# One of the four S5 input maps moved from GpSimd to VectorE, ahead of the key means

**Profile.** How to read it: one execution, slowest core, us unless ns; L and a number is a source line. 1 busy time by engine, 2 the same in 40 slices (tenths; PEclk the granted TensorE clock), 3 DMA queues, 4 the chain that set the end, 5 groups by cost and what they waited for, 6 DMA issues and landing times.

```text
span 247.2 us, 8622 instructions; the slowest of 8 cores (241.7 to 247.2 us)
## 1 busy us (share of the span) xinstructions
PE 212.2 (86%) x3384; PEld 184.7 (75%) x3384; DVE 142.9 (58%) x324; ACT 99.8 (40%) x220; POOL 82.1 (33%) x98
## 2 busy tenths in 40 slices
PE   6576999999899683999998876696999998998992
PEld 6576999998899572888873666686887876877750
DVE  0598996993599962998998120145344344344441
ACT  1792859289854128330430300064133233223331
POOL 1264277889898878146260000000000000000000
PEclk9979999999999866799999999686788888888887
DMA  5999996979968999929669999999899999990001
GB/s 124 260 319 309 316 341 242 323 148 202 340 210 259 289 302 308 337 99 321 186 219 303 309 324 341 296 341 311 321 316 308 310 325 291 324 318 13 5 0 42
DMA packets 19495, 63.35 MB, mean 256 GB/s; under 512 B 2304, under 2 KB 3456, under 8 KB 19200
## 3 DMA queue, kind: packets, MB, share of 16 engines
q1 hardware_dynamic: 18880, 62.02, 80.1%
q10 hardware_dynamic: 576, 0.79, 1.3%
HBM read 61.59 MB, written 1.21 MB: 254 GB/s over the span
## 4 chain that ended last, share of the span: by engine, by line
PE 62%; DVE 18%; issue 10%; ACT 4%; DMA 3%; DVEq 0%; SPq 0%; ACTq 0%
PE ps L1081 21%; PE ps L1299 9%; PE ps L1091 7%; PE ps L1019 7%; PE ps L1005 5%; DMA xraw<-x_seq 3%; PE ps L1143 2%; PE ps L1183 2%; DVE sq L704 1%; PE ps L1065 1%; DVE tmpn L703 1%; DVE wul L712 1%; PE ps L1226 1%; DVE red L849 1%; PE ps L1291 1%
## 5 line engine op out<-in xcount | busy, mean ns | idle before, releaser
L1081 PEld LDWEIGHTS ps<-z,raw 128*64 128x64 f32 x1408 | 56.1, 157 | 16.6 <-issue 16.2
L1081 PE MATMUL ps<-z,raw 128*64 128x66 f32 x1408 | 55.8, 243 | 4.9 <-issue 4.1
L682 ACT ACTIVATE cv<-ut,cols 128x64 f32<-128x64 f32 x44 | 17.0, 432 | 37.1 <-DVE ut L976 36.9
L1299 PE MATMUL ps<-raw,act 128*64 128x512 f32 x88 | 29.6, 704 | 1.2 <-issue 0.5
L1019 PE MATMUL ps<-x,wuh 128*128 128x264 f32 (+1 forms) x128 | 20.5, 299 | 5.9 <-DVE x L709 4.0
L985 DVE SCALAR_TENSOR_TENSOR cv<-ut,cols,cv 128x64 f32<-128x64 f32 x88 | 21.2, 281 | 6.2 <-ACT cv L682 5.1
L976 DVE TENSOR_TENSOR ut<-ps,nv 128x132 f32<-128x132 f32 x22 | 6.5, 295 | 31.1 <-PE ps L1081 30.9
L1019 PEld LDWEIGHTS ps<-x,wuh 128*128 128x128 f32 x128 | 17.9, 198 | 7.1 <-issue 7.1
L1081 PE MATMUL ps<-xw,raw 128*64 128x66 f32 x576 | 19.1, 223 | 0.2 <-issue 0.2
L1081 PEld LDWEIGHTS ps<-xw,raw 128*64 128x64 f32 x576 | 17.8, 137 | 1.8 <-issue 1.6
L1143 PE MATMUL ps<-vh,x 128*128 128x256 f32 x80 | 15.3, 285 | 0.0
(11 more groups left out here) (226 smaller groups left out, 397.0 us busy)
## 6 DMA issues: line engine op xcount, KB each, us to landing
raw<-w_stream SPq DMA_DIRECT2D x100, 512.0 KB, 6.7
xraw<-x_seq SPq DMA_DIRECT2D x8, 265.0 KB, 8.8
wur<-w_u SPq DMA_DIRECT2D x8, 256.0 KB, 9.2
kr<-w_kv SPq DMA_DIRECT2D x1, 1024.0 KB, 15.7
vr<-w_kv SPq DMA_DIRECT2D x1, 1024.0 KB, 18.4
u_turn<-u_s SPq DMA_DIRECT2D x1, 928.0 KB, 5.7
uc<-u_turn SPq DMA_DIRECT2D x8, 116.0 KB, 4.8
bt<-scan_bt SPq DMA_DIRECT2D x1, 512.0 KB, 3.6
```

Of the source, the lines that this page charges most:

```text
L682: act.activation(cv[f % 2][:, part], ut[f % 2][:, part, 0:OWN], ACT.Identity, bias=cols[:, C_CB + t:C_CB + t + 1], scale=cols[:, C_CW + t: ...
L1081: ins = pe.matmul(out[part], w_[:, k, part], x[:, k, :], start=k == 0, stop=k == KD - 1)
L1299: ins = pe.matmul(ps[PARTS[half], DOWN_BANK, :], hidden[:, k, :], w_[:, half * D // 2:(half + 1) * D // 2], start=False, stop=k == KF - 1, ...
```

**Old kernel.**

| | before |
|---|---|
| measured, median of 3 runs | 248.02 us (247.12 to 249.86) |
| profiled execution | 248.73 us |
| its span, slowest core (of 241.7 to 247.2) | 247.2 us |
| granted clock of that core, mean | 0.884 |
| TensorE busy | 212.2 us (86%) |
| VectorE busy | 142.9 us (58%) |
| ScalarE busy | 99.8 us (40%) |
| GpSimd busy | 82.1 us (33%) |
| chain that ended last | TensorE 62%, VectorE 18%, issue 10%, ScalarE 4%, DMA 3% |

**Reference program.**

```python
q = rmsnorm(q.reshape(b, l, SB_HEADS, SB_HEAD_DIM), q_norm_g)
k = rmsnorm(k.reshape(b, l, SB_HEADS, SB_HEAD_DIM), k_norm_g)
attn = stick_breaking_attention(q, k, v)
...
abar_re = mag * jnp.cos(lam_im * step)
abar_im = mag * jnp.sin(lam_im * step)
...
bu_re = jnp.einsum('blgh,gph->blgp', u, bbar_re)
bu_im = jnp.einsum('blgh,gph->blgp', u, bbar_im)
# scan of x_t = abar * x_(t-1) + bu_t, complex
y = (jnp.einsum('blgp,ghp->blgh', xr, c_re)
     - jnp.einsum('blgp,ghp->blgh', xi, c_im) + d_skip * u)
...
mixed = (jax.nn.sigmoid(gate_a) * (attn @ w_attn_proj)
         + jax.nn.sigmoid(gate_s) * (ssm @ w_ssm_proj))
h = h + mixed @ w_o
xn = rmsnorm(h, norm2_g)
up = causal_dwconv(xn @ w_up, conv_w, conv_b)
gate_f, val_f = jnp.split(up, 2, axis=-1)
h = h + (jax.nn.silu(gate_f) * val_f) @ w_down
```

**Modification.** VectorE forms map 1 with six operations of its own, after the keys and the angle tables and ahead of the key means. It waits for `xw_set`, for the input B, and for `u_out`, since the scratch for the cross terms, `red`, lies over `u_s`. GpSimd's loop leaves map 1 out, so `g_set` reaches 3 instead of 4. TensorE's transposes of map 1 wait for the new semaphore `g_dve`, and so does ScalarE before it writes `w_dec`, which lies in `red`.

```diff
--- before.py
+++ after.py
@@ -283,7 +283,7 @@
             "kvh_set", "kvl_set", "k_ps", "k_set", "rv_ps", "rv_set", "v_ps", "v_set"))
         q_set, qsq_set, ksq_set, kss_ps, kss_v, kr_a, kn_set, qn_set = (sem(n) for n in (
             "q_set", "qsq_set", "ksq_set", "kss_ps", "kss_v", "kr_a", "kn_set", "qn_set"))
-        gate_set = sem("gate_set")
+        gate_set, g_dve = sem("gate_set"), sem("g_dve")
         g_set, g_t, win_set, cpad_set, dmat_set = (sem(n) for n in ("g_set", "g_t", "win_set", "cpad_set", "dmat_set"))
         st_ps, st_read, bu_ps, bu_read, pool_scan, scan_pool, scan_dve, y_ps, yg_set = (sem(n) for n in (
             "st_ps", "st_read", "bu_ps", "bu_read", "pool_scan", "scan_pool", "scan_dve", "y_ps", "yg_set"))
@@ -450,7 +450,7 @@
             tt(xw[:], xres[:], cols[:, C_G1:C_G1 + KD].unsqueeze(2).broadcast_to([P, KD, W]), ALU.mult)
             pool.tensor_tensor(xw[:], xw[:], rb[:, PRE:L].unsqueeze(1).broadcast_to([P, KD, W]), ALU.mult)\
                 .then_inc(xw_set, 1)
-            for r in range(1, KS):
+            for r in range(2, KS):
                 input_map(r)
 
             pool.wait_ge(v_ps, KT)
@@ -611,6 +611,7 @@
             v_out(3)
 
             act.wait_ge(u_out, 16)
+            act.wait_ge(g_dve, 1)
             for i in range(PAIRS):
                 ins = act.activation(w_dec[:, i, :], const[:, K_CI:K_CI + NC], ACT.Exp, scale=s(S_LST8)[:, i:i + 1])
             ins.then_inc(tab_sin, 1)
@@ -812,6 +813,26 @@
                 ins.then_inc(k_set, 1)
             less_whole(1)
 
+            dve.wait_ge(xw_set, 1)
+            dve.wait_ge(b_in, 16)
+            dve.wait_ge(u_out, 16)
+            shape = [P, RP, T8, GH]
+            powers = [pw[:, c, :, pair_cols(1)].rearrange("p n r -> p r n").unsqueeze(3).broadcast_to(shape)
+                      for c in range(2)]
+            inputs = [braw[:, c, pair_cols(1), :].unsqueeze(2).broadcast_to(shape) for c in range(2)]
+            maps = [g_in[:, 1, c] for c in range(2)]
+            cross = red[:].rearrange("p a b r c -> p (a b r c)")[:, 0:RP * T8 * GH]\
+                .rearrange("p (r n h) -> p r n h", n=T8, h=GH)
+            for c, op in enumerate((ALU.subtract, ALU.add)):
+                dve.tensor_tensor(maps[c], powers[0], inputs[c], ALU.mult)
+                link(dve.tensor_tensor(cross, powers[1], inputs[1 - c], ALU.mult))
+                ins = dve.tensor_tensor(maps[c], maps[c], cross, op)
+                if c:
+                    ins.then_inc(g_dve, 1)
+                    dve.wait_ge(g_dve, 1)
+                else:
+                    link(ins)
+
             dve.wait_ge(kss_ps, 1)
             for t, c0, c1, bank, col in KSS_CUTS:
                 ins = dve.tensor_scalar((acc, nv)[t][:, c0:c1], ps[:, bank, col:col + c1 - c0], EPS, None, ALU.add)
@@ -1040,7 +1061,10 @@
             def turn_map(n):
 
                 r, c = divmod(n, 2)
-                pe.wait_ge(g_set, r + 1)
+                if r == 1:
+                    pe.wait_ge(g_dve, 1)
+                else:
+                    pe.wait_ge(g_set, max(r, 1))
                 pe.wait_ge(const_in, 16)
                 if n == 0:
                     pe.wait_ge(rv_set, 1)
```

**Effect.** Change in run time: +3.1%.

The changed kernel took 256.19 us (median of 4 runs, 255.07 to 257.45) against 248.47 us for the kernel before beside it: ratio 1.031, 95% interval 1.024 to 1.039. It is slower by 7.7 us. Some executions of every kernel here fall into a slower state, in which the cores of one die show a lower granted clock; they are left out of every ratio and time that follows.

What follows compares the result with a forecast made beforehand. The prediction took the chain of waits where the change acts to run through VectorE. A delay of 5.3 us plus 2 for the clock, minus 2.0 and 3.7, gave +1.6 us: 249.8 us, range 247.0 to 253.2.

Steps and rivals of the forecast that it cites:

- The chain up to the squared q: VectorE's six operations ahead of the key means take 8.4 us, so means and squared q come 5.3 us late.
- The clock: TensorE's values and gates after its wait of over 6 us: a lowered clock adds 2 us.
- The gain: At TensorE's scores: q ready near 83 us saves 2.0 us of waiting, scores at full clock save 3.7 us.

**Why the prediction was wrong.**

The forecast was 249.8 us, with at most 253.2; the kernel took 256.19 us against 248.47, ratio 1.031 (1.024 to 1.039).

**Main cause.** VectorE's six operations take 9.55 us (9.3 to 9.6 over the cores) and stand ahead of work that TensorE needs next in its own fixed order. The key means start late on VectorE, ScalarE squares q behind their roots, and TensorE waits for the squared q 7.2 to 7.5 us instead of 0.9. With the same six operations moved behind the refined q, that wait was 0.9 us on every core and the ratio 1.003 (0.997 to 1.009); they took 5.0 us there, since GpSimd was done. With them moved only six instructions later than in the change, behind the key means, the squared q was in time, but TensorE waited 5.9 us (slowest core) for the next thing it needs, ScalarE's copy of the second half of the first map. ScalarE makes that copy behind the root of the q means, and VectorE adds epsilon to those means only behind the six operations and the first key root. The ratio was 1.027 (1.021 to 1.033).

**The chain up to the squared q: right in kind, short by 1.2 us.** I put the six operations at 8.4 us and the squared q 5.3 us late. They took 9.3 to 9.6 us, and the squared q came 6.5 us late (medians 67.1 and 73.6). GpSimd beside them was indeed the reason that they are long: with GpSimd held back until they were done they took 4.28 us, TensorE's wait fell to 1.2 to 2.4 us, and the ratio to 1.011 (0.999 to 1.023). The Trainium skill (SBUF — State Buffer, section "Who interferes with whom") says that a VectorE instruction with two SBUF inputs contends with a GpSimd instruction that reads SBUF, for a pair of ports under an exclusive lock. The traces agree that the two slow each other: on the slowest core 1.41 to 1.78 us each beside GpSimd, 0.69 us alone.

**The clock: it came as forecast.** I put 2 us on the low clock after the long wait, a round figure without a sum behind it, so that its size fits is in part luck. Between TensorE's product on the squared q and the gates the delay grew by 2.0 us (from 6.5 to 8.5), and on one core the value products ran at a granted clock of 0.50 for 4.8 us behind the wait.

**The gain: the step that failed.** I took off 2.0 us for TensorE's wait for q and 3.7 us for scores at the full clock without a gap, 5.7 us in all; 0.7 us came, as the delay fell only from 8.5 us at the gates to 7.8 when the scores were done. q was ready near 83 us as forecast (83.0, median) and the wait for it did go, since that was 8 to 10 us ahead of TensorE. (The 2.0 us were those of the slowest core before; the median core had waited 1.3 us, and two cores not at all.) But the scores still took 8.0 us in the median core (7.1 before). TensorE's gap between the first mask products grew from 1.6 to 2.9 us, and behind it the 16 remaining score rows took 3.2 to 3.5 us on five of the eight cores, at a granted clock of 0.59 on the slowest, and 1.96 us on the other three; before, too, they were slow on five cores (3.3 to 3.7 us) and took 1.96 us on three.

I had read that gap as a companion of the wait. It belongs to the weight stream: it stands at the same instruction on every core, and with the weight queue of the kernel before held back until q was ready, and nothing else changed, it was gone on all cores, the scores took 3.4 us on six of them, and they were done 3.2 us earlier. So scores near the 3.7 us that the forecast left them are possible, but only without the gap, and the change does not take it away. The wait for q had partly covered it. With GpSimd relieved of the map, nothing given to VectorE and map 2 used twice, q was ready at 79.3 instead of 84.3 us, and the ratio was 0.998 (0.990 to 1.005): the wait had no worth of its own. With GpSimd forming all its maps again and VectorE's six operations kept, the ratio was 1.027 (1.013 to 1.042), as for the change within the intervals. The sum without the gain is 5.3 + 2 = 7.3 us. Measured are 6.5 + 2.0 = 8.5 us at the gates, 7.8 us when the scores were done, 6.3 us in the time of the two profiled executions, and 7.7 us between the medians of all runs.

The Trainium skill (Runtime: NRT & Kernel Launch, section "Instruction fetch mechanics") says that instructions are fetched in blocks of 256 over the engine's own DMA queue while the block before is executed. The trace agrees with the block: from the gap among the gates to the gap between the mask products there are 117 gate products, 4 score products and 2 mask products, each with a weight load, 246 instructions without the waits and marks between them. The slowest core of the changed kernel has 14 such gaps of over 0.25 us through the whole kernel, with no engine or transfer named as what ended them, and they lie 123 to 132 products apart, or two or three times that. That the gaps are late instructions is inferred from these distances; that the weight stream makes them is what the run with the held queue shows. The page calls the cost of a block boundary mostly hidden; if these gaps are the boundaries, the one between the mask products costs 1.2 to 3.9 us beside the weight stream, and the measurement decides.

**What was left out: the weight stream.** The last values are late, and with them the weight queue, which goes on 8.5 us later than before (82.3 instead of 73.8 us). Holding the queue of the kernel before back for 11 us, 2.6 us longer than the change does, cost 1.4% (0.6 to 2.2) although the scan was done 2.5 us earlier. So a part of the 7.7 us can come over the stream. It is not needed for a loss of this size, though: with the six operations moved six instructions later the queue went on at 73.9 us, and the ratio was still 1.027. In the change both delays have the same origin, TensorE's wait, and how its loss divides between them was not separated.

**What to carry to other kernels.**

Before work is put into an engine's idle time, list what the other engines' fixed orders need from behind it: here 9.55 us of work went into 4.24 us of idle time, and two results on the way, the squared q and ScalarE's copy of a map, not the refined q at the end, were what TensorE needed first. The same work behind the refined q was free within 1%, and took only 5.0 us there. Count the idle slot against the length that the operations have beside their neighbour on the other engine, not alone. And count as a gain only a wait that nothing lies under: the relief moved q by 5 us and the time by nothing.

**What the runs showed of the hardware that was not expected.**

- In the kernel before TensorE stood still at fixed instructions, once among the gates (seven of the eight cores) and once between two mask products, for 3.9 us in all in the median core with the wait for q, and both gaps vanished on all eight cores when the DMA engines were at 0.02 to 0.12 instead of 0.94 (core 3) in the 10 us before. Heavy loads thus cost TensorE time even where no product waits for a weight. On the slowest core of the changed kernel its 14 gaps of this kind add up to about 25 us of 253.3.
- The same product of 512 columns took 0.69 us on VectorE alone and 1.41 to 1.78 us beside GpSimd, and GpSimd's own went from 1.1 to between 1.4 and 1.8 us. Small operations suffer most: one of 132 columns took 0.30 us alone and 1.13 to 1.37 us beside GpSimd. Of a map each, 4.28 us on VectorE and 7.75 us on GpSimd (58.03 to 65.78 before, with VectorE little at work), the pair beside each other takes 9.55 us, so that only some 2.5 us of the sum are saved.
- Stopping the weight queue for 11 us sped the middle of the kernel up by 2.5 us and slowed the whole by 1.4%.
